# HGRN value rows: token tiles 2 to 7 as three pairs by seven half products

## The chip, the core and the metric

The kernel runs on one core of one Trainium2 chip. The metric is the device time of one execution, in microseconds (us); the less, the better. TensorE does the matrix products, VectorE, ScalarE and GpSimd the work on single elements, SyncE issues most of the transfers. In the rows they are PE (and PEld for its loads of stationary operands), DVE, ACT, POOL and SP.

## What is computed

Two layers of a streaming encoder over 1024 tokens of width 1024, in float32: layer 0 mixes tokens by RWKV-7, layer 1 by HGRN2, and each ends in a mixture of 32 experts. The change lies in the input projection of layer 1:

```python
def hgrn2_mixer(h, lb, w_in, norm_g, w_out):
    ...
    proj = h @ w_in
    q, f_raw, i, g = jnp.split(proj, [HG_FD, 2 * HG_FD, 2 * HG_FD + D], axis=-1)
    ...
    v = i.astype(f32).reshape(B, T, HG_HEADS, HG_DV)
```

Here h is the layer's input after the sum of the experts' rows and an RMS norm, D is 1024 and HG_FD is 512. The value rows v are thus one product of 1024 tokens x 1024 by 1024 x 1024. The other columns of w_in (512 for q, 512 for f, 1024 for g) are called the ring's columns here.

## The kernel before

The stage is `hgrn_project`. It works on 8 token tiles of 128 tokens. Its tensors: `h` (tokens as rows; in the trace trunk_h), `u` (the normed tokens turned, so that the width lies on partitions; trunk_mixed), `wide` (the two halves of 512 value columns of w_in; trunk_early and trunk_late), `key` (two buffers of 128 x 1024 for finished value rows; moe_buffers_out), `ring` (two slots of 256 ring columns; trunk_kept), `scaled` (normed rows before they are turned; moe_x) and 8 banks of PSUM, each 128 x 512.

A tile i passes through four steps, each on its own engine, and every engine takes its work in the order of the code:

- combine: VectorE adds the rows of the token's two experts to h (L3365, two instructions that depend on each other; both inputs lie in SBUF). Tile 0 has a path of its own.
- norm: ScalarE squares and sums, takes the inverse root in two small steps and writes the scaled rows (L3255 to L3263).
- turn: TensorE transposes the tile into banks 0 and 1 in 8 pieces (`turn(i)`, L3208), and VectorE multiplies by the gain on its way to u (L3371, one input in PSUM). This second part sets the semaphore `gained`.
- rows: TensorE multiplies the tile by both halves of `wide` (L3223, 8 products of 128 x 128 by 128 x 512 for each half), with the turn of the next tile between the two halves. VectorE copies both banks to `key` (`evict`, L3349), and ScalarE issues their transfer to DRAM (`keep_rows`, L3248).

VectorE's order for tile i is combine(i), gain(i), evict(i - 1); combine(i + 1) therefore stands behind evict(i - 1), which waits for the products of tile i - 1.

Behind the value rows come the ring's columns, 8 pairs of column tiles. There the kernel already uses Strassen's method (`Seven`): a pair of column tiles by 1024 tokens, with the width split in two, would be 8 half products of 4 matrix instructions each; it is 7 (P1 to P7) with sums before and behind. GpSimd makes the sums of weights (S1 to S4, `add_up_weights`, L163 to L168) and one of the sums of tokens (L3339), VectorE the other three sums of tokens (T1, T2 and T4, L3377 to L3381) and the seven sums behind the products, in place in `key` and two more buffers (L207). The program's matrix instruction on float32 stands as two records in the trace, so a half product is 8 records.

Of the kernel before, what the change touches and what calls it, by code (L numbers as in the profile page):

```python
# [141 lines left out]
class Seven:  # L142
# [2982 lines left out]
def hgrn_project(nc, io, c, d, r, e, room, first, h, u, decays, block):  # L3125

    with Stage(nc, "hproj") as s:
# [21 lines left out]
        pair_pe = s.progress("pair_pe", Seven.STEPS, credit=2)  # L3149
        pair_dve = s.progress("pair_dve", Seven.SUMS, credit=2)  # L3150
# [13 lines left out]
        seven = Seven([psum[:, n, :] for n in (2, 3, 0, 1)], u, factors)  # L3164
        blocks = [r.x_t[:, n * (KT // 2):(n + 1) * (KT // 2), :] for n in range(2)]
        blocks += [r.x[:, n // 2, n % 2 * HALF:(n % 2 + 1) * HALF].rearrange("p (k e) -> p k e", e=P) for n in range(4)]
        rooms = [blocks[0:3], blocks[3:6]]

        @block.sync
        def _(sp):  # L3170
            for b in range(2):
                sp.wait_ge(scattered[b], r.all_scattered(b))
            sp.wait_ge(r.used, last_use(0))
            sp.dma_start(rows[0], by_token[0:P, :, :]).then_inc(r.early_in[0], 16)
            first.load_wide(sp, r.used, 1)
            sp.wait_ge(r.rows_final, 1)
            def keep_trunk(tile):
                sp.dma_start(d.trunk_rows[tile * P:(tile + 1) * P, :], h[:, tile, :]).then_inc(trunk_kept, 16)

            for tile in range(1, TT):  # L3180
                if tile >= 4:
                    sp.wait_ge(combined, 2 * (tile - 3))
                sp.dma_start(rows[tile % 4], by_token[tile * P:(tile + 1) * P, :, :]).then_inc(rows_in[tile % 4], 16)
                if tile >= 4:
                    keep_trunk(tile - 4)
                if tile >= TT - 2:
                    first.load_ring(sp, tile - (TT - 2))
            for tile in range(TT - 4, TT):
                sp.wait_ge(combined, 2 * (tile + 1))
                keep_trunk(tile)  # L3190
            for n in range(2, len(first.columns)):
                sp.wait_ge(pair_pe.sem, pair_pe.after("P4", n - 2))
                first.load_ring(sp, n)
                if n == first.gates:
                    for b in range(2):
                        sp.wait_ge(keys_out[b], 16 * (HG_PAIRS // 2))
                        sp.wait_ge(pair_stored[b], 16 * G_PAIR)
                    for span in range(decays.SPANS):
                        decays.load(sp, d, span)

        @block.tensor
        def _(t):
# [12 lines left out]
            for i in range(TT):  # L3215
                t.wait_ge(gained, i + 1)
                if i >= 2:
                    t.wait_ge(rows_dve, i - 1)
                for a in range(NH):
                    if i == 0:  # L3220
                        t.wait_ge(first.wide_in[a], 16)
                    for k in range(KT):
                        mm = t.matmul(psum[:, 4 + 2 * (i % 2) + a, :], u[:, k, i * P:(i + 1) * P], wide[a][:, k, :],  # L3223
                                      start=(k == 0), stop=(k == KT - 1))
                    if a == 0 and i + 1 < TT:
                        turn(i + 1)
                mm.then_inc(rows_pe, 1)

            pair_pe.open(t)
            for n in range(N_PAIRS):  # L3230
                for name in Seven.STEPS:
                    if name == "P1":
                        t.wait_ge(first.ring_in[n % 2], 16 * (n // 2) + 16)
                    if name == "P6":
                        t.wait_ge(weights_summed, 4 * n + (5 if n else 4))
                        t.wait_ge(tokens_summed, 2)
                    if name == "P7":
                        t.wait_ge(weights_summed, 5)
                    if name == "P4":
                        t.wait_ge(tokens_summed, 3)  # L3240
                    seven.bank_read(t, copied, pair_dve, n, name)
                    seven.product(t, n, name, ring[n % 2], rooms[n % 2]).then_inc(pair_pe.sem, 1)

        @block.scalar
        def _(a):
            def keep_rows(i):
                a.wait_ge(rows_dve, i + 1)
                a.dma_start(d.v_rows[i * P:(i + 1) * P, :], key[i % 2][:]).then_inc(rows_out[i % 2], 16)  # L3248

            a.preload_act_table_set("natural_log_exp_and_others")  # L3250
            for i in range(TT):
# [12 lines left out]
                if i >= 2:  # L3264
                    keep_rows(i - 2)
            for i in range(TT - 2, TT):
                keep_rows(i)

            def copy(n):
                a.wait_ge(pair_pe.sem, pair_pe.after("P1", n))  # L3270
# [58 lines left out]
        def _(g):  # L3329
            g.wait_ge(r.used, last_use(NINTH))  # L3330
            decays.set_zero_rows(g)
            g.wait_ge(turned, TT)
            for n in range(N_PAIRS):
                g.wait_ge(first.ring_in[n % 2], 16 * (n // 2) + 16)
                seven.add_up_weights(g, ring[n % 2], rooms[n % 2], weights_summed, 4 * n + (1 if n else 0))
# [6 lines left out]
        def _(v):  # L3342
# [18 lines left out]
            for i in range(TT):  # L3361
                if i:
                    v.wait_ge(rows_in[i % 4], (i - (i % 4 == 0) * 4) // 4 * 16 + 16)
                for choice in range(2 if i else 0):
# [3 lines left out]
                    if choice == 0:  # L3368
                        v.wait_ge(combined, 2 * i + 1)
                v.wait_ge(turned, i + 1)  # L3370
                v.tensor_tensor(u[:, :, i * P:(i + 1) * P], turn_p, gain, ALU.mult).then_inc(gained, 1)  # L3371
                if i:
                    evict(i - 1)
            t1, t2, _, t4 = factors
            v.wait_ge(gained, TT)
            v.wait_ge(trunk_kept, 16 * TT)
            v.tensor_tensor(t1, seven.of_tokens(0, 1), seven.of_tokens(0, 0), ALU.subtract).then_inc(tokens_summed, 1)  # L3377
            v.wait_ge(tokens_summed, 1)
            v.tensor_tensor(t2, seven.of_tokens(1, 1), t1, ALU.subtract).then_inc(tokens_summed, 1)
            v.wait_ge(tokens_summed, 2)  # L3380
            v.tensor_tensor(t4, seven.of_tokens(1, 0), t2, ALU.subtract).then_inc(tokens_summed, 1)  # L3381
            evict(TT - 1)
            pair_dve.open(v)

            def add_up(n, *whats):
                for what in whats:
# [381 lines left out]
```

## Time and profile before

| | us |
|---|---|
| three timed runs | 2607.48, 2614.66, 2617.32 (median 2614.66) |
| the profiled execution | 2612.05 |
| its span, first to last instruction | 2610.3 |
| TensorE busy, share of the span | 94% |
| mean granted TensorE clock, share of full speed | 0.981 |

Timeline rows read: start (us from the span's start), busy time (us), engine, line, operation, output<-input, shapes, count, and in square brackets the idle time of the engine just before and what ended it. A row with a count stands for that many instructions one behind the other. Ends of matrix instructions are modelled: the next one's start is the better mark, and consecutive rows overlap by some 0.16 us.

### The profile page before, as it was taken

Reading aid. Unit: us, or ns where it says so; the run is one execution under the profiler, and the core shown is the slowest. Engines: PE = TensorE matmul, PEld = TensorE weight load, DVE = VectorE, ACT = ScalarE, POOL = GpSimd, SP = SyncE. Lnnn points to the kernel's source line nnn. Section 1 sums busy time; section 2 is a strip of 40 time slices with the busy share of each in tenths; the row PEclk is TensorE's granted clock in tenths of the full one; section 3 lists DMA queues with packets and bytes.
Section 4 is the critical chain, followed back from the end, with each engine's and each line's share of the span. In section 5 each row is a group of like instructions: output and inputs, shape, how many; then the busy total and the mean of one; then the engine's idle time right before and its main releaser. Section 6 shows DMA issues by size and latency. Waiting matters only on the chain. (4 is left out here: it accounts for less than half of the span.)

```text
span 2610.3 us, 42546 instructions
## 1 busy us (share of the span) xinstructions
PE 2453.6 (94%) x17850; PEld 1268.7 (49%) x17850; DVE 971.7 (37%) x1787; ACT 638.9 (24%) x1156; POOL 442.3 (17%) x455
## 2 busy tenths in 40 slices
PE   6999998888888989999999999998999799999998
PEld 3344444777776544343344344443945443334443
DVE  7335434677775352111111134215843611111114
ACT  4443001566664220000000121311633100000000
POOL 0022521344443001000001003121011100000000
PEclk8999999999999989999999999999999899999999
DMA  3334335333333437999999851261551789999997
GB/s 130 145 129 152 106 118 165 95 90 82 92 100 125 162 120 303 415 426 422 417 426 427 339 213 65 97 193 65 165 185 56 281 332 425 424 417 426 428 427 296
DMA packets 216552, 618.83 MB, mean 237 GB/s; under 512 B 40193, under 2 KB 157058, under 8 KB 189746
## 3 DMA queue, kind: packets, MB, share of 16 engines
q1 hardware_dynamic: 188946, 534.69, 53.5%
q10 hardware_dynamic: 14288, 48.25, 4.7%
q0 software_dynamic: 13136, 33.25, 3.2%
q8 instruction: 140, 2.29, 0.4%
q14 instruction: 42, 0.34, 0.0%
HBM read 540.96 MB, written 89.66 MB: 242 GB/s over the span
## 5 line engine op out<-in xcount | busy, mean ns | idle before, releaser
L2621 PE MATMUL moe_psum<-trunk_late,moe_x_t 128*64 128x512 f32 (+2 forms) x912 | 344.2, 593 | 0.9 <-DVE moe_x_t L2748 0.9
L2580 DVE TENSOR_TENSOR moe_buffers_both<-moe_buffers_both,moe_psum 128x512 f32<-128x512 f32 x46 | 49.9, 1085 | 625.2 <-ACT moe_buffers_both L2794 625.2
L2621 PE MATMUL moe_psum<-trunk_early,moe_x_t 128*64 128x512 f32 (+2 forms) x512 | 215.7, 602 | 2.5 <-ACT moe_x_t L2092 2.5
L2621 PEld LDWEIGHTS moe_psum<-trunk_late,moe_x_t 128*64 128x64 f32 (+2 forms) x912 | 121.4, 151 | 162.3 <-issue 161.2
L2636 POOL DMA_INDIRECT expert_rows<-moe_buffers_out,moe_scatter_row x45 | 45.7, 1016 | 869.6 <-DVE moe_buffers_out L2760 861.3
L2621 PE MATMUL moe_psum<-trunk_mixed,moe_x_t 128*64 128x512 f32 (+2 forms) x448 | 181.9, 593 | 0.0
L2794 ACT ACTIVATE moe_buffers_both<-moe_psum 128x512 f32<-128x512 f32 x46 | 27.5, 597 | 612.6 <-PE moe_psum L2621 612.6
L1934 PE MATMUL moe_psum<-trunk_late,trunk_mixed 128*128 128x512 f32 x384 | 170.4, 597 | 0.0
L2621 PE MATMUL moe_psum<-trunk_kept,moe_x_t 128*128 128x512 f32 (+2 forms) x368 | 147.9, 593 | 0.9 <-DVE moe_x_t L2748 0.9
L1445 ACT ACTIVATE scan_x<-scan_psum 64x256 f32<-64x256 f32 x320 | 121.2, 379 | 53.5 <-PE scan_psum L1519 29.5
L2621 PE MATMUL moe_psum<-trunk_late,moe_buffers_act_t 128*64 128x512 f32 (+2 forms) x304 | 134.2, 594 | 0.0
L1524 PE MATMUL scan_psum<-scan_xp,scan_x 64*64 64x128 f32 (+1 forms) x2048 | 118.8, 261 | 6.0 <-issue 6.0
L1519 PE MATMUL scan_psum<-scan_x,scan_xp 64*64 64x64 f32 x2048 | 92.4, 228 | 29.4 <-ACT scan_x L1445 14.6
L2760 DVE COPY moe_buffers_out<-moe_psum 128x512 f32<-128x512 f32 x45 | 31.1, 692 | 230.1 <-PE moe_psum L2621 230.1
L2621 PEld LDWEIGHTS moe_psum<-trunk_early,moe_x_t 128*64 128x64 f32 (+2 forms) x512 | 74.9, 157 | 84.1 <-issue 80.8
L2621 PE MATMUL moe_psum<-trunk_early,moe_buffers_act_t 128*128 128x512 f32 (+1 forms) x288 | 112.7, 593 | 0.0
L1934 PEld LDWEIGHTS moe_psum<-trunk_late,trunk_mixed 128*128 128x128 f32 x384 | 71.8, 192 | 82.4 <-issue 82.4
L2803 ACT ACTIVATE moe_buffers_out<-moe_psum 128x512 f32<-128x512 f32 x45 | 26.9, 597 | 326.4 <-PE moe_psum L2621 326.4
L1524 PEld LDWEIGHTS scan_psum<-scan_xp,scan_x 64*64 64x64 f32 x2048 | 100.9, 133 | 6.4 <-issue 6.4
L1519 PEld LDWEIGHTS scan_psum<-scan_x,scan_xp 64*64 64x64 f32 x2048 | 77.1, 133 | 47.8 <-ACT scan_x L1445 39.8
L2621 PE MATMUL moe_psum<-trunk_mixed,moe_buffers_act_t 128*64 128x512 f32 (+2 forms) x384 | 99.0, 594 | 0.0
L809 PE MATMUL proj_psum<-front_mix,trunk_late 128*128 128x512 f32 x224 | 97.5, 593 | 0.8 <-ACT trunk_late L966 0.8
(522 smaller groups left out, 4419.8 us busy)
## 6 DMA issues: line engine op xcount, KB each, us to landing
trunk_late<-in_moe_w_in SPq DMA_DIRECT2D x49, 2048.0 KB, 19.7
trunk_early<-in_moe_w_in SPq DMA_DIRECT2D x28, 2048.0 KB, 20.4
trunk_mixed<-in_moe_w_in SPq DMA_DIRECT2D x22, 2048.0 KB, 21.8
trunk_kept<-in_moe_w_in SPq DMA_DIRECT2D x19, 2048.0 KB, 23.0
trunk_mixed<-in_moe_w_out SPq DMA_DIRECT2D x18, 2048.0 KB, 23.9
trunk_early<-in_moe_w_out SPq DMA_DIRECT2D x18, 2048.0 KB, 24.8
trunk_late<-in_moe_w_out SPq DMA_DIRECT2D x15, 2048.0 KB, 21.9
trunk_ninth<-in_moe_w_out SPq DMA_DIRECT2D x10, 2048.0 KB, 22.4
```

Source lines behind the costliest of these rows:

```text
L809: mm = pe.matmul(psum[:, bank + half, :], ring[slot][:, k, part * P:(part + 1) * P], src[:, k, half * HALF:(half + 1) * HALF], start=(k == ...
L1445: back = a.activation(x[j % 2][other[head], half[h], :], slim(X_BANK + h)[own[head]], ACT.Copy)
L1519: square = t.matmul(slim(X_BANK + h)[own[head], at, :], xp_old[other[head], m, 0, :], x_old[other[head], m, :], start=True, stop=True)
L1524: factor = t.matmul(wide(XP_BANK + h)[other[head], at, columns], x_old[other[head], m, :], xp_old[other[head], m].rearrange("p a t -> p (a ...
L1934: mm = t.matmul(psum[:, 2 * (i % 2) + a, :], u[:, k, i * P:(i + 1) * P], w_out[a][:, k, :], start=(k == 0), stop=(k == KT - 1))
L2580: return v.tensor_mul(self.act[:].rearrange("p (k q) -> p k q", k=FF // P), self.silu[:].rearrange(by_row, k=FF // P), self.value_p.rearra ...
L2621: mm = t.matmul(psum[rows, bank + a, :], left[:, k0 + k, rows], weights.units[unit.slot][:, k, a * HALF:(a + 1) * HALF], start=(part != "h ...
L2636: return g.indirect_dma_start(out=d.expert_rows, in_=out, in_offset=None, out_offset=bass.IndirectOffsetOnAxis(ap=rows, axis=0), bounds_ch ...
L2760: v.tensor_copy(e.out[n % 2][:, HALF:D], e.out_p[:, HALF:D]).then_inc(r.kept_out if n == STEPS - 1 else out_high, 1)
L2794: a.activation(e.silu[:], e.gate_p, ACT.Silu).then_inc(silu_ready, 1)
L2803: a.activation(e.out[(n - 1) % 2][:, 0:HALF], e.out_p[:, 0:HALF], ACT.Copy, scale=gate).then_inc(r.kept_out if n == STEPS else out_low, 1)
```

## The change

Tiles 0 and 1 stay as they were. Tiles 2 to 7 become three pairs. In a pair, the 256 tokens take the place that the pair of column tiles has in the ring, and the 512-column halves of `wide` take the place of the tokens. The sums of `wide` (T1 to T4) are made once: T1, T2 and T4 by GpSimd as soon as tile 0 has been turned, T3 by VectorE behind evict(1) and ahead of combine(3). The sums of a pair's tiles (S1 to S4) are made by GpSimd after the gain of the pair's second tile. Products go to six banks (2 to 7), VectorE adds them up in `key` as in the ring, and ScalarE copies P1.

```diff
+class RowsSeven(Seven):
+    STEPS = ["P1", "P2", "P6", "P7", "P5", "P3", "P4"]
+    SUMS = ["U2", "C00", "U3", "C11", "U4", "C01", "C10"]
...
+class ValueRows(RowsSeven):
+    PAIRS = 3
...
+    def add_up_rows(self, g, pair, made):
+        a00, a01, a10, a11 = (self.of_weights(self.slot(pair), k_half, tile) for tile in range(2) for k_half in range(2))
+        s1, s2, s3, s4 = self.rooms
+        g.tensor_tensor(s1, a10, a11, ALU.add).then_inc(made, 1)
+        g.wait_ge(made, 4 * pair + 1)
+        g.tensor_tensor(s2, s1, a00, ALU.subtract).then_inc(made, 1)
+        g.tensor_tensor(s3, a00, a10, ALU.subtract).then_inc(made, 1)
+        g.wait_ge(made, 4 * pair + 3)
+        g.tensor_tensor(s4, a01, s2, ALU.subtract).then_inc(made, 1)
...
         @block.tensor
...
-            for i in range(TT):
+            for i in range(2):
...
+            for n in range(V):
+                for name in RowsSeven.STEPS:
+                    if name == "P1":
+                        t.wait_ge(gained, 2 * n + 3)
+                    if name == "P6":
+                        t.wait_ge(gained, 2 * n + 4)
+                        t.wait_ge(weights_summed, 4 * n + 2)
+                        t.wait_ge(tokens_summed, N_FACTORS)
+                    if name == "P7":
+                        t.wait_ge(weights_summed, 4 * n + 3)
+                    if name == "P3":
+                        t.wait_ge(weights_summed, 4 * n + 4)
+                    if n == 0 and name in ("P6", "P5"):
+                        t.wait_ge(rows_dve, 1 if name == "P6" else 2)
+                    values.bank_read(t, copied, pair_dve, n, name)
+                    values.product(t, n, name).then_inc(pair_pe.sem, 1)
+                    if n == 0 and name == "P1":
+                        turn(3)
+                    if n < V - 1 and name in ("P6", "P5"):
+                        turn(2 * n + (4 if name == "P6" else 5))
...
         @block.gpsimd
...
+            g.wait_ge(turned, 1)
+            for a in range(NH):
+                g.wait_ge(first.wide_in[a], 16)
+            t1, t2 = row_factors
+            g.tensor_tensor(t1, values.of_tokens(0, 1), values.of_tokens(0, 0), ALU.subtract).then_inc(tokens_summed, 1)
+            g.wait_ge(tokens_summed, 1)
+            g.tensor_tensor(t2, values.of_tokens(1, 1), t1, ALU.subtract).then_inc(tokens_summed, 1)
+            g.wait_ge(tokens_summed, 2)
+            for k in range(KT // 2):
+                last_part = g.tensor_tensor(fourth[k], values.of_tokens(1, 0)[:, k, :], t2[:, k, :], ALU.subtract)
+            last_part.then_inc(tokens_summed, 1)
+            for n in range(V):
+                g.wait_ge(gained, 2 * n + 4)
+                if n:
+                    g.wait_ge(pair_pe.sem, pair_pe.after("P3", n - 1))
+                values.add_up_rows(g, n, weights_summed)
...
         @block.vector
...
+            gained_columns(0)
+            for i in range(1, 4):
+                combine_choices(i)
+                gained_columns(i)
+                if i < 3:
+                    evict(i - 1)
+                if i == 2:
+                    v.wait_ge(tokens_summed, N_FACTORS - 1)
+                    v.tensor_tensor(values.factors[2], values.of_tokens(1, 1), values.of_tokens(0, 1),
+                                    ALU.subtract).then_inc(tokens_summed, 1)
+            pair_dve.open(v)
+            for n in range(V):
+                if n < V - 1:
+                    combine_choices(2 * n + 4)
+                    gained_columns(2 * n + 4)
+                    combine_choices(2 * n + 5)
+                add_up_values(n, *RowsSeven.SUMS[0:5])
+                if n < V - 1:
+                    gained_columns(2 * n + 5)
+                add_up_values(n, *RowsSeven.SUMS[5:])
+            t1, t2, _, t4 = factors
...
```

The ring takes the same new order of products and sums, with P2 now second, and its T1 is made behind the last sum of the third pair.

TensorE, from the second half of tile 1 on. Before (L3223 are products of value rows, L3208 turns):

```order
L3223 MATMUL moe_psum<-trunk_late,trunk_mixed 128x512 x8
L3223 MATMUL moe_psum<-trunk_early,trunk_mixed 128x512 x8
L3208 MATMUL moe_psum<-ident,moe_x 128x128 x8
L3223 MATMUL moe_psum<-trunk_late,trunk_mixed 128x512 x8
L3223 MATMUL moe_psum<-trunk_early,trunk_mixed 128x512 x8
```

Now (L3295 as L3223 before, L3282 turns, L272 half products: P1, P2, P6, P7, P5 of the first pair):

```order
L3295 MATMUL moe_psum<-trunk_late,trunk_mixed 128x512 x8
L272 MATMUL moe_psum<-trunk_early,trunk_mixed 128x512 x4
L3282 MATMUL moe_psum<-ident,moe_x 128x128 x8
L272 MATMUL moe_psum<-trunk_early,trunk_mixed 128x512 x4
L272 MATMUL moe_psum<-trunk_ninth,moe_buffers_both 128x512 x4
L3282 MATMUL moe_psum<-ident,moe_x 128x128 x8
L272 MATMUL moe_psum<-trunk_late,moe_buffers_act_t 128x512 x4
L272 MATMUL moe_psum<-trunk_late,moe_buffers_both 128x512 x4
```

The turn of tile 3 stands behind 4 matrix instructions after tile 1, where it stood behind 8.

VectorE, from combine(2) on. Before (L3365 combine, L3371 gain, L3349 evict):

```order
L3365 SCALAR_TENSOR_TENSOR trunk_h<-trunk_late,moe_gates,trunk_h 128x1024 x2
L3371 TENSOR_TENSOR trunk_mixed<-moe_psum,norm_cols 128x8x128
L3349 COPY moe_buffers_out<-moe_psum 128x1024
L3365 SCALAR_TENSOR_TENSOR trunk_h<-trunk_late,moe_gates,trunk_h 128x1024 x2
L3371 TENSOR_TENSOR trunk_mixed<-moe_psum,norm_cols 128x8x128
```

Now (L3495 combine, L3503 gain, L3480 evict, L3525 T3):

```order
L3495 SCALAR_TENSOR_TENSOR trunk_h<-trunk_late,moe_gates,trunk_h 128x1024 x2
L3503 TENSOR_TENSOR trunk_mixed<-moe_psum,norm_cols 128x8x128
L3480 COPY moe_buffers_out<-moe_psum 128x1024
L3525 TENSOR_TENSOR trunk_late<-trunk_late 128x2048
L3495 SCALAR_TENSOR_TENSOR trunk_h<-trunk_late,moe_gates,trunk_h 128x1024 x2
L3503 TENSOR_TENSOR trunk_mixed<-moe_psum,norm_cols 128x8x128
```

T3 stands between evict(1) and combine(3).

GpSimd, behind the two fills that open its part of the stage. Now (L3449 T1, L3451 T2, L3454 T4, L249 to L254 S1 to S4 of the first pair):

```order
L3172 MEMSET trunk_ninth 128x512 x2
L3449 TENSOR_TENSOR trunk_late<-trunk_late,trunk_early 128x2048
L3451 TENSOR_TENSOR trunk_ninth<-trunk_late 128x2048
L3454 TENSOR_TENSOR trunk_late<-trunk_early,trunk_ninth 128x512 x2
L3454 TENSOR_TENSOR trunk_ninth<-trunk_early,trunk_ninth 128x512 x2
L249 TENSOR_TENSOR moe_buffers_both<-trunk_mixed 128x512
L251 TENSOR_TENSOR moe_buffers_both<-moe_buffers_both,trunk_mixed 128x512
```

Before, the fills were followed by the ring's sums of weights, which wait for the last turn.

## Rows read from the trace of the kernel before

**Rows 1.** The page's first part: busy us, share of the span, instructions of each engine.

```profile
PE 2453.6 (94%) x17850; PEld 1268.7 (49%) x17850; DVE 971.7 (37%) x1787; ACT 638.9 (24%) x1156; POOL 442.3 (17%) x455
```

**Rows 2.** By stretch: length, busy us (instructions) of each engine, PEclk, DMA share, GB/s.

```profile
1538.50:1625.80 87.30, 87.30 (x233) 40.21 (x232) 36.08 (x24) 13.97 (x25) 20.02 (x9) 1.00 0.25 92
1625.80:1818.00 192.20, 192.20 (x449) 84.93 (x447) 58.80 (x84) 39.81 (x43) 32.02 (x25) 1.00 0.36 119
```

**Rows 3.** Timeline of TensorE, value rows and the ring's start.

```profile
1503.28 1.97 PE L3208 MATMUL moe_psum<-ident,moe_x 128*128 128x128 f32 x8 [5.46 <-ACT moe_x L3263]
1506.56 9.11 PE L3223 MATMUL moe_psum<-trunk_early,trunk_mixed 128*128 128x512 f32 x16 [1.32 <-DVE trunk_mixed L3371]
1515.99 1.10 PE L3208 MATMUL moe_psum<-ident,moe_x 128*128 128x128 f32 x8 [0.32 <-ACT moe_x L3263]
...
1538.52 7.03 PE L3223 MATMUL moe_psum<-trunk_early,trunk_mixed 128*128 128x512 f32 x16
1545.44 1.09 PE L3208 MATMUL moe_psum<-ident,moe_x 128*128 128x128 f32 x8
1546.37 7.03 PE L3223 MATMUL moe_psum<-trunk_late,trunk_mixed 128*128 128x512 f32 x16
...
1625.82 3.60 PE L198 MATMUL moe_psum<-trunk_mixed,trunk_kept 128*128 128x512 f32 x8
1629.26 3.60 PE L198 MATMUL moe_psum<-trunk_h,moe_x_t 128*128 128x512 f32 x8
```

**Rows 4.** Timeline of VectorE in the same stage.

```profile
1510.41 2.60 DVE L3365 SCALAR_TENSOR_TENSOR trunk_h<-trunk_early,moe_gates,trunk_h 128x1024 f32<-128x1024 f32 x2 [3.90 <-DMA trunk_early<-expert_rows]
...
1538.72 1.23 DVE L3349 COPY moe_buffers_out<-moe_psum 128x1024 f32<-128x1024 f32 x1 [5.64 <-PE moe_psum L3223]
1539.86 2.60 DVE L3365 SCALAR_TENSOR_TENSOR trunk_h<-trunk_late,moe_gates,trunk_h 128x1024 f32<-128x1024 f32 x2
1546.57 1.22 DVE L3371 TENSOR_TENSOR trunk_mixed<-moe_psum,norm_cols 128x1024 f32<-128x1024 f32 x1 [4.11 <-PE moe_psum L3208]
...
1613.43 3.83 DVE L3377 TENSOR_TENSOR trunk_h<-trunk_mixed 128x2048 f32<-128x2048 f32 x1
```

**Rows 5.** Timeline of ScalarE, norm of tile 3.

```profile
1542.49 1.06 ACT L3255 ACTIVATE trunk_late<-trunk_h 128x1024 f32<-128x1024 f32 x1 [11.83 <-DVE trunk_h L3365]
...
1544.24 1.15 ACT L3263 ACTIVATE moe_x<-trunk_h,hproj_inv 128x1024 f32<-128x1024 f32 x1
```

**Rows 6.** Timeline of GpSimd in the stage.

```profile
1505.68 0.99 POOL L3106 MEMSET trunk_ninth<- 128x512 f32 x2 [1.84 <-issue]
1605.47 1.27 POOL L163 TENSOR_TENSOR moe_x_t<-trunk_kept 128x512 f32<-128x512 f32 x1 [98.80 <-PE moe_psum L3208]
...
1610.61 4.51 POOL L3339 TENSOR_TENSOR trunk_h<-trunk_mixed 128x2048 f32<-128x2048 f32 x1
```

**Rows 7.** Timelines of VectorE, then GpSimd, in an earlier stage, 238 to 288 us.

```profile
238.41 1.23 DVE L659 TENSOR_TENSOR proj_out<-proj_out,proj_hid 128x1024 f32<-128x1024 f32 x1 [3.79 <-ACT proj_hid L919]
239.67 2.17 DVE L662 TENSOR_TENSOR trunk_late<-proj_out,trunk_late 128x1024 f32<-128x1024 f32 x1
241.76 0.68 DVE L207 TENSOR_TENSOR proj_out<-proj_out,proj_psum 128x512 f32<-128x512 f32 x1
281.95 4.41 DVE L252 COPY lead_room<-up_incl 128x64 f32<-128x64 f32 x1
...
238.48 2.28 POOL L166 TENSOR_TENSOR trunk_late<-trunk_late 128x512 f32<-128x512 f32 x1
281.76 4.55 POOL L893 TENSOR_TENSOR trunk_late<-front_mix,lead_room 128x2048 f32<-128x2048 f32 x1
```

**Rows 8.** Stretches as in rows 2, around pauses of TensorE.

```profile
429.40:434.90 5.50, 0.02 (x2) 0.02 (x2) 3.85 (x4) 0.49 (x1) 0.49 (x1) 0.73 0.57 182
434.90:438.80 3.90, 3.90 (x58) 3.78 (x60) 0.85 (x2) 1.65 (x3) 0.03 (x1) 0.50 0.41 113
1503.30:1510.60 7.30, 5.98 (x13) 3.40 (x14) 1.41 (x2) 0.00 (x0) 1.53 (x3) 0.50 0.56 195
```

More of the change, by code:

```diff
@@ L207, in sum_up, with __init__, bank_read @@
         return v.tensor_tensor(to, of, self.bank(pair, self.BEHIND[what]), ALU.add)
+class RowsSeven(Seven):
+    STEPS = ["P1", "P2", "P6", "P7", "P5", "P3", "P4"]
+    SUMS = ["U2", "C00", "U3", "C11", "U4", "C01", "C10"]
+    def __init__(self, banks, tokens, factors, ahead):
+        super().__init__(banks, tokens, factors)
+        self.ahead = ahead
+    def bank_read(self, engine, copied, summed, pair, step):
+        n = 7 * pair + self.STEPS.index(step) - len(self.banks)
+        if n < 0:
+            return
+        pair, step = n // 7 + self.ahead, self.STEPS[n % 7]
+        if step == "P1":
+            engine.wait_ge(copied, pair + 1)
+        else:
+            engine.wait_ge(summed.sem, summed.after(self.READ_BY[step], pair))
@@ new lines, with __init__, of_tokens, slot @@
+class ValueRows(RowsSeven):
+    PAIRS = 3
+    def __init__(self, banks, halves, factors, rooms, u):
+        super().__init__(banks, halves, factors, 0)
+        self.rooms, self.u = rooms, u
+    def of_tokens(self, k_half, half):
+        return self.tokens[half][:, k_half * (KT // 2):(k_half + 1) * (KT // 2), :]
+    def slot(self, pair):
+        return self.u[:, :, (2 * pair + 2) * P:(2 * pair + 4) * P]
+    def add_up_rows(self, g, pair, made):
[7 more added lines that the diff above has]
+        g.tensor_tensor(s4, a01, s2, ALU.subtract).then_inc(made, 1)
+    def product(self, t, pair, step):
+        slot = self.slot(pair)
+        s1, s2, s3, s4 = self.rooms
+        t1, t2, t3, t4 = self.factors
+        def rows_of(block):
+            return [block[:, k, :] for k in range(KT // 2)]
+        left, right = {"P1": (self.of_weights(slot, 0, 0), rows_of(self.of_tokens(0, 0))),
+                       "P2": (self.of_weights(slot, 1, 0), rows_of(self.of_tokens(1, 0))),
+                       "P3": (s4, rows_of(self.of_tokens(1, 1))),
+                       "P4": (self.of_weights(slot, 1, 1), t4),
+                       "P5": (s1, rows_of(t1)),
+                       "P6": (s2, rows_of(t2)),
+                       "P7": (s3, rows_of(t3))}[step]
+        for k in range(KT // 2):
+            mm = t.matmul(self.bank(pair, step), left[:, k, :], right[k], start=(k == 0), stop=(k == KT // 2 - 1))
+        return mm
@@ L3263, in _ @@
                 a.activation(scaled[:, i % 2, :], h[:, i, :], ACT.Copy, scale=inv[:, i:i + 1]).then_inc(norm.sem, 1)
-                if i >= 2:
+                if i in (2, 3):
                     keep_rows(i - 2)
-            for i in range(TT - 2, TT):
-                keep_rows(i)
+                if i == 3:
+                    copy_rows(0)
+                if i == 5:
+                    keep_rows(2)
+                    keep_rows(3)
+                if i == 6:
+                    copy_rows(1)
+            keep_rows(4)
+            keep_rows(5)
+            copy_rows(2)
+            keep_rows(6)
+            keep_rows(7)
             def copy(n):
-                a.wait_ge(pair_pe.sem, pair_pe.after("P1", n))
+                a.wait_ge(pair_pe.sem, pair_pe.after("P1", V + n))
                 if n == 0:
@@ L3277, in made @@
             def made(n, tile):
-                a.wait_ge(pair_dve.sem, pair_dve.after(("C01", "C10")[tile], n))
+                a.wait_ge(pair_dve.sem, pair_dve.after(("C01", "C10")[tile], V + n))
                 return outs[n % 2][tile]
@@ L3334, in _ @@
                 g.wait_ge(first.ring_in[n % 2], 16 * (n // 2) + 16)
-                seven.add_up_weights(g, ring[n % 2], rooms[n % 2], weights_summed, 4 * n + (1 if n else 0))
+                if n == 1:
+                    g.wait_ge(pair_pe.sem, pair_pe.after("P3", V - 1))
+                seven.add_up_weights(g, ring[n % 2], rooms[n % 2], weights_summed, 4 * V + 4 * n + (1 if n else 0))
                 if n == 0:
@@ L3360, in _, with combine_choices @@
                                    scalar=r.kept_gate[:, 0:1], op0=ALU.mult, op1=ALU.add).then_inc(combined, 2)
[L3361 to L3364, printed above, removed]
+            def combine_choices(i):
+                v.wait_ge(rows_in[i % 4], (i - (i % 4 == 0) * 4) // 4 * 16 + 16)
+                for choice in range(2):
                     v.scalar_tensor_tensor(out=h[:, i, :], in0=rows[i % 4][:, choice, :], in1=h[:, i, :],
```

83 lines of the change are left out of this document (53 added, 30 removed).

## The prediction, made before the changed kernel had run

> **What bounds the kernel now.** I read the page's shares first: TensorE is busy 94% of the span and no other engine 40% [rows 1], so a change counts where it shortens TensorE's work or makes it wait. Then the stretches of this stage: from 1538.5 us (tile 2 begins) to 1625.8 (the ring begins) TensorE is busy 87.30 of 87.30 us, and through the ring 192.20 of 192.20 [rows 2]. It never waits here. The timelines show why that is close. A tile takes two halves of 6.9 us and a turn of 0.93 (1545.44 to the next start) [rows 3]. The turn of tile 3 needs combine(3) and its norm, and combine(3) starts only behind evict(1): evict at 1538.72, combine at 1539.86 for 2.60 us, norm from 1542.49, scaled rows from 1544.24 for 1.15, and the turn at 1545.44 [rows 3, 4, 5]. That chain is 6.92 us long from tile 1's last product and lies beside just 6.9 us of products. It is hidden with nothing to spare.
>
> **What is saved.** A half product starts every 3.43 us (1625.82 to 1629.26) [rows 3]. Three pairs by 7 in place of 8: 3 x 3.43 = 10.3 us less on TensorE. Five turns lie in this stretch before and after. The rest is what the new order makes TensorE wait.
>
> **Wait 1: the turn of tile 1, behind GpSimd.** GpSimd's T1 starts when its fills end, 1505.68 + 0.99 = 1506.7 [rows 6] (turn 0 is over by then, 1503.28 + 1.97 [rows 3]). A GpSimd sum of this size takes 4.51 us [rows 6], so T1 ends at 1511.2 and T2 follows. In that time, at 1510.41, the expert rows of tile 1 land and VectorE begins combine(1) [rows 4]. The rows show that these two engines exclude each other, instruction by instruction, where VectorE reads two inputs from SBUF and in some copies: GpSimd's L166 (1.27 alone, as L163 shows) begins beside VectorE's L659 and takes 2.28, until 240.76; VectorE's L662, as large as L659 (1.23), takes 2.17 and ends 1.08 after L166; VectorE's T1 at 1613.43 takes 3.83, that is, 1.6 more than it would from GpSimd's end at 1615.12; and a VectorE copy of 64 columns took 4.41 us, from 281.95 to 286.36, beside one GpSimd sum that ended at 286.31 [rows 4, 6, 7]. With one input in PSUM nothing was lost (L207, 0.68 at 241.76) [rows 7]. After each instruction the other engine's turn comes. So here: the first instruction of combine(1) waits until 1511.2, runs 1.3 until 1512.5; T2 takes the place between the two and holds it 4.51, until 1517.0; the second runs until 1518.3. Before, combine(1) ended at 1510.41 + 2.60 = 1513.0. It is 5.3 us late, and so is the turn of tile 1, which set TensorE's pace before (0.32 of waiting at 1515.99 [rows 3]): **+5.3**. Bounds: 0 if a long GpSimd sum lets go in between; +6.7 if the rows land after T2 has begun (the first instruction then waits for T2's end at 1515.8, one piece of T4 comes between, and the second ends at 1519.7).
>
> The Trainium skill, in "SBUF — State Buffer", section "SBUF: two separate sides", says the same and against this change: the port pair that VectorE and GpSimd share is an exclusive lock for a whole instruction, taken by VectorE where it has two SBUF inputs, and the loser blocks. The trace agrees (4.41 us for a 64-column copy). Read as a shared bandwidth instead, the sum would be some 5 us less.
>
> **The clock behind wait 1.** TensorE then stands still for 5.7 us. After pauses of that size the rows show half the clock: 5.5 us at 429.4, then 0.50 for the 3.90 us that follow; 5.46 us at 1497.8, then 0.50 until 1510.6 [rows 3, 8]. 0.50 is 1.2 GHz, 1.00 is 2.4. The first case costs half of 3.9, 1.95 us; the second, 2.08 on the 16 products (9.11 in place of 7.03) and 0.9 on the turn (1.97 for 1.10) [rows 3]. I take **+2.0** (1.0 to 3.2).
>
> **Wait 2: the turn of tile 3.** On TensorE it now stands 3.43 us after tile 1 (P1 alone), not 6.9. On VectorE, T3 has come in ahead of combine(3). GpSimd is idle there: T4 in four pieces of 1.27 [rows 6] from 1518.3 is over at 1523.5, and its next work waits for tile 3. So T3 is not held and costs twice a 1024-column instruction, 2 x 1.23 less an overlap of 0.1, 2.35 (bounds: 2.1, what remains of 3.83 from 1615.1 on, and 3.83, a held one [rows 4, 6]). Chain from tile 1's last product: 0.20 + 1.14 (evict) + 2.35 (T3) + 2.63 (combine) + 2.95 (norm) = 9.27; less P1's 3.43: **+5.8** (5.6 to 7.3).
>
> **Wait 3: P6 of the first pair.** P6 needs S2, GpSimd's second sum after gain(3). Again a pause of 5.8 us, so the turn is slow, 1.87. Then 0.20 + 1.22 for the gain [rows 4]. Then GpSimd's S1 and S2 alternate with the two instructions of combine(4), which VectorE begins at once: 1.25 + 1.27 + 1.25 + 1.27 = 5.0. P6 starts 8.3 us after the turn's start. TensorE alone would need 0.93 + 3.43 = 4.36 at full clock: **+4.0**. P2 at half clock lies inside that (1.87 + 6.86 = 8.7 at most). Bounds: +1.5 (S1 and S2 not held: 1.87 + 0.20 + 1.22 + 2.54 = 5.8) and +4.4 (the 8.7).
>
> **What stays hidden.** Turns 4 and 6 follow P6 and have 3 us to spare. Turns 5 and 7: from P6's end 0.93 + 0.20 + 1.14 + 2.63 + 2.95 = 7.85 us against 0.93 + 2 x 3.43 = 7.80: +0.05 each, as before. S1 to S4 of pairs 2 and 3 start when P3 of the pair before is done and have two products (6.9 us) and more for 2.6; they hold combine(6) for 1.2 us, of the 2.8 it has. VectorE's 21 sums of 0.69 have PSUM inputs and fit beside. The ring's T1 and T2 now come after the third pair's last sum: 0.2 + 0.68 + 1.0 (GpSimd's S4 of the second ring pair) + 2 x 2.3 = 6.5 us, and the ring's P6 starts after P1 and P2, 6.87: nothing (up to +0.9). In the ring's new order P3 needs C00, which stands behind U2; U2 waits for P6, at 10.3 us of a pair of 24, and P3 starts at 17.2. GpSimd's first pair of ring sums is still far ahead. Tail and scan only shift.
>
> **Sum.** -10.3 + 5.3 + 2.0 + 5.8 + 4.0 + 0.2 = **+7.0 us**. Against the profiled execution, 2612.05 + 7 = 2619; that execution lies 2.6 us below the median of the three runs (2614.66), and the mean of all four is 2612.9. I take **2620 us**. Its own range, from the terms' bounds: -10.3 + 5.3 + 1.0 + 5.6 + 1.5 = +3.1 to -10.3 + 6.7 + 3.2 + 7.3 + 4.4 + 1.0 = +12.3, that is 2616 to 2625.
>
> **The rivals.**
> A, *GpSimd doesn't hold combine(1)* (T1 starts later than the rows land, or a waiting VectorE instruction goes ahead of T2). For it: only one of the rows has a GpSimd sum of 4.5 us with a VectorE instruction waiting right behind it, and none has a pair of dependent ones. Against it: in each of these rows the engines alternate. Then waits 2 and 3 and the saving are left: -10.3 + 5.8 + 4.0 = -0.5, 2612; with the clock full after wait 2 as well, down to -3, 2610. No change, or a little faster.
>
> B, *the clock stays low*, on the far side: after both pauses TensorE runs 10 us at half, more than the 7.3 us at 0.50 that ended at 1510.6 [rows 8], and all of it falls on products. Each then costs 5.1 in place of 2.0 and of what wait 3 hides: +3.1 and +1.2 more, and with T2 ahead of both instructions of combine(1) +1.3: 7.0 + 5.6 = +12.6, 2626. It decides over 0.5% when the half clock outlasts the restart by about 10 us. Against it: dense work got its clock back after 3.9 us at 434.9 [rows 8].
>
> C, *it saves what it says*: waits 1 to 3 hidden, -10.3, 2603. It would need combine(3) ready 5.8 us earlier than its chain allows. Even this is under 0.5%.
>
> **How the numbers follow.** 0.5% of 2613 is 13 us, about what a measurement of this kernel can tell from no change; the three runs alone spread over 9.8 us. Forecast 0.66, A 0.16, B 0.12, C and others 0.06. The range takes the forecast's own, A's upper half and B's lower half: 2610 to 2627. Faster by over 0.5%: 0.02, from C and chance. Slower by over 0.5% (above 2626): half of B and a tenth of the forecast, 0.13. Same: 0.85.
>
> **What would show it.** Step by step in the new trace: TensorE idle about 5.7 us before the turn of tile 1, released by ScalarE, and combine(1) 7.9 us long from 1510.4; PEclk 0.50 for 3 to 10 us behind it; TensorE idle 5.8 us before the turn of tile 3; P6 waiting 1 to 3 us on GpSimd; no idle time from there to the end of the ring; the ring starting near 1633 in place of 1625.8. If combine(1) ends by 1514, A is right. If a later turn or any ring product waits over 1 us, what I called hidden was wrong.

## The result and the profile after

| | median us (lowest to highest) | ratio to the kernel before, 95% interval | profiled execution: span |
|---|---|---|---|
| kernel before | 2616.61 (2607.28 to 2623.52) | | 2610.3 |
| changed kernel | 2621.33 (2615.73 to 2631.82) | 1.0031 [1.0022, 1.0040] | 2630.1 |

The change makes the kernel 0.3% slower (0.2% in a second comparison, below): seven products in place of eight cost time here. The page's first part of the changed kernel stands beside [rows 1]:

```profile
PE 2455.9 (93%) x17826; PEld 1270.2 (48%) x17826; DVE 978.4 (37%) x1803; ACT 639.8 (24%) x1159; POOL 465.7 (18%) x473
```

TensorE is busy 2.3 us longer in a span that is 19.8 us longer. Most of that is not the change's: the profiled execution is the longest of 20. By its timeline 1511.1 us passed before the first turn and 991.5 from the ring's start to the end of the span; in the kernel before they are 1503.3 and 984.5, in the eight profiles of the runs below 1497.9 to 1510.8 and 983.9 to 987.6. So I compare one stretch, from the first turn of this stage to the ring's start: 122.54 us before, 127.55 after, **+5.0**. The timeline of TensorE in the changed kernel (start, length, engine, line, operation; in brackets the idle time ahead and what ended it) answers to [rows 3]:

```profile
1511.09 1.97 PE L3282 MATMUL moe_psum<-ident,moe_x 128*128 128x128 f32 x8 [5.45 <-ACT moe_x L3366]
1514.38 9.30 PE L3295 MATMUL moe_psum<-trunk_early,trunk_mixed 128*128 128x512 f32 x16 [1.32 <-DVE trunk_mixed L3503]
1528.44 1.48 PE L3282 MATMUL moe_psum<-ident,moe_x 128*128 128x128 f32 x8 [4.76 <-ACT moe_x L3366]
1529.71 8.38 PE L3295 MATMUL moe_psum<-trunk_late,trunk_mixed 128*128 128x512 f32 x16
...
1544.85 1.09 PE L3282 MATMUL moe_psum<-ident,moe_x 128*128 128x128 f32 x8
...
1552.65 3.60 PE L272 MATMUL moe_psum<-trunk_early,trunk_mixed 128*128 128x512 f32 x8
1561.77 1.97 PE L3282 MATMUL moe_psum<-ident,moe_x 128*128 128x128 f32 x8 [5.52 <-ACT moe_x L3366]
1563.53 5.11 PE L272 MATMUL moe_psum<-trunk_early,trunk_mixed 128*128 128x512 f32 x8
1569.62 3.67 PE L272 MATMUL moe_psum<-trunk_ninth,moe_buffers_both 128*128 128x512 f32 x8 [0.98 <-issue]
1573.13 1.04 PE L3282 MATMUL moe_psum<-ident,moe_x 128*128 128x128 f32 x8
...
1638.64 7.03 PE L198 MATMUL moe_psum<-trunk_mixed,trunk_kept 128*128 128x512 f32 x16
```

Three waits of TensorE are new: 4.76 us ahead of the turn of tile 1 (L3282 at 1528.44; 0.32 before), 5.52 ahead of the turn of tile 3 (1561.77), 0.98 ahead of P6 (1569.62). The slow restarts show as longer rows: the turns take 1.48 and 1.97 in place of 1.09, P2 5.11 in place of 3.60. VectorE and then GpSimd, beside [rows 4, 6]:

```profile
1518.17 7.29 DVE L3495 SCALAR_TENSOR_TENSOR trunk_h<-trunk_early,moe_gates,trunk_h 128x1024 f32<-128x1024 f32 x2 [3.85 <-DMA trunk_early<-expert_rows]
...
1552.85 1.23 DVE L3480 COPY moe_buffers_out<-moe_psum 128x1024 f32<-128x1024 f32 x1 [5.64 <-PE moe_psum L3295]
1553.99 2.28 DVE L3525 TENSOR_TENSOR trunk_late<-trunk_late 128x2048 f32<-128x2048 f32 x1
1556.19 2.60 DVE L3495 SCALAR_TENSOR_TENSOR trunk_h<-trunk_late,moe_gates,trunk_h 128x1024 f32<-128x1024 f32 x2
1563.77 1.22 DVE L3503 TENSOR_TENSOR trunk_mixed<-moe_psum,norm_cols 128x1024 f32<-128x1024 f32 x1 [4.99 <-PE moe_psum L3282]
1564.91 3.48 DVE L3495 SCALAR_TENSOR_TENSOR trunk_h<-trunk_early,moe_gates,trunk_h 128x1024 f32<-128x1024 f32 x2
```

```profile
1513.48 0.99 POOL L3172 MEMSET trunk_ninth<- 128x512 f32 x2 [1.84 <-issue]
1514.43 4.50 POOL L3449 TENSOR_TENSOR trunk_late<-trunk_late,trunk_early 128x2048 f32<-128x2048 f32 x1
1519.02 5.37 POOL L3451 TENSOR_TENSOR trunk_ninth<-trunk_late 128x2048 f32<-128x2048 f32 x1
...
1565.08 2.23 POOL L249 TENSOR_TENSOR moe_buffers_both<-trunk_mixed 128x512 f32<-128x512 f32 x1 [34.81 <-DVE trunk_mixed L3503]
1567.39 2.13 POOL L251 TENSOR_TENSOR moe_buffers_both<-moe_buffers_both,trunk_mixed 128x512 f32<-128x512 f32 x1
1569.48 1.26 POOL L252 TENSOR_TENSOR moe_buffers_act_t<-trunk_mixed 128x512 f32<-128x512 f32 x1
```

combine(1) (1518.17) takes 7.29 us in place of 2.60. Its two instructions, each as a row of its own:

```profile
1518.17 1.84 DVE L3495 SCALAR_TENSOR_TENSOR trunk_h<-trunk_early,moe_gates,trunk_h 128x1024 f32<-128x1024 f32 x1 [3.85 <-DMA trunk_early<-expert_rows]
1520.05 5.41 DVE L3495 SCALAR_TENSOR_TENSOR trunk_h<-trunk_early,moe_gates,trunk_h 128x1024 f32<-128x1024 f32 x1
```

T1 (1514.43 to 1518.93) holds the first, which ends at 1520.01; T2 ends at 1524.39 and the second instruction only behind it, at 1525.46. T2 was held in its turn, by the first instruction: its row reads 5.37 and not T1's 4.50. Ahead of combine(3) (1556.19) stand evict(1) and T3. combine(4) (1564.91) takes 3.48, S1 and S2 2.23 and 2.13, where S3 takes 1.26: again they alternate. The profile names no engine for the wait of P6 (issue), but P6 starts at 1569.62, 0.10 us behind the end of S2 (1569.52). The stretches, as in [rows 2, 8]: the first pause and its restart, the second pause and its restart, from there to the ring, and the ring.

```profile
1523.70:1528.40 4.70, 0.00 (x0) 0.00 (x0) 1.76 (x1) 2.79 (x5) 4.62 (x4) 1.00 0.98 309
1528.40:1532.40 4.00, 3.96 (x12) 2.40 (x13) 1.23 (x1) 0.00 (x0) 1.87 (x2) 0.58 0.82 293
1556.30:1561.70 5.40, 0.00 (x0) 0.00 (x0) 2.45 (x2) 2.78 (x6) 0.00 (x0) 0.82 0.33 64
1561.70:1566.60 4.90, 4.83 (x12) 3.11 (x13) 2.79 (x3) 0.50 (x2) 1.52 (x1) 0.50 1.00 336
1566.60:1638.60 72.00, 71.02 (x189) 32.70 (x188) 27.88 (x31) 12.26 (x22) 27.84 (x20) 1.00 0.21 82
1638.60:1831.07 192.47, 192.47 (x449) 84.93 (x447) 64.48 (x87) 39.81 (x43) 33.69 (x26) 1.00 0.36 119
```

The clock reads 0.58 in the first restart and 0.50 (1.2 GHz) in the second, and 1.00 after it. From the first P6 to the ring's start 69.02 us pass, and 19 half products of 3.43 and four turns of 0.93 are 68.9; in the ring TensorE is busy 192.47 of 192.47 us. What was called hidden is hidden.

### The profile page after: what moved, and what is told of

It is laid out like the page before. It is cut to its first block and busy times, and to the rows that moved or that the text cites. A ratio compares the mean times of both kernels' runs of the same rounds, so it can differ in the third digit from the quotient of the medians.

```text
span 2630.1 us, 42563 instructions
## 1 busy us (share of the span) xinstructions
PE 2455.9 (93%) x17826; PEld 1270.2 (48%) x17826; DVE 978.4 (37%) x1803; ACT 639.8 (24%) x1159; POOL 465.7 (18%) x473
```

## The experiments

My theory: the three waits are there for the causes that the prediction names, and they are all that stands between the change and its 10 us. Six edits of the changed kernel, one of the kernel before, and the changed kernel again. In the table, "stretch" is from the first turn to the ring's start in the profile; the pauses are TensorE's ahead of the turns of tiles 1 and 3 and of the first P6. 0.1% is 2.6 us.

| kernel | stretch us | pauses us | ratio to before, 95% interval |
|---|---|---|---|
| before | 122.54 | 0.32, 0, - | |
| changed | 127.55 | 4.76, 5.52, 0.98 | 1.0031 [1.0022, 1.0040] |
| changed again | 127.52 | 4.94, 5.52, 1.17 | 1.0017 [1.0002, 1.0032] |
| before, with T1 and T2 | 128.72 | 4.82, 0, - | 1.0028 [1.0014, 1.0042] |
| sums late | 121.12 | 0, 5.52, 0.96 | 0.9994 [0.9981, 1.0006] |
| sums in pieces | 123.05 | 1.58, 5.52, 1.76 | 1.0004 [0.9993, 1.0016] |
| T3 later | 125.73 | 4.64, 3.32, 1.64 | 1.0022 [1.0007, 1.0037] |
| combine(3) first | 122.34 | 5.00, 0, 2.45 | 1.0005 [0.9994, 1.0015] |
| both, combine(4) late | 114.59 | 0.26, 0, 2.45 | 0.9971 [0.9959, 0.9983] |
| both | 112.71 | 0.23, 0, 0.63 | 0.9964 [0.9953, 0.9976] |

**The sums alone, in the kernel before.** On GpSimd, ahead of its wait for the last turn:

```diff
             decays.set_zero_rows(g)
+            g.wait_ge(turned, 1)
...
+            g.tensor_tensor(t1, wide[1][:, 0:KT // 2, :], wide[0][:, 0:KT // 2, :], ALU.subtract).then_inc(first_choice, 1)
+            g.wait_ge(first_choice, 3)
+            g.tensor_tensor(t2, wide[1][:, KT // 2:KT, :], t1, ALU.subtract).then_inc(first_choice, 1)
             g.wait_ge(turned, TT)
```

> The kernel before, with T1 and T2 added on GpSimd at the place where the changed kernel makes them (nothing reads them); TensorE's, VectorE's and ScalarE's work is that of before. Theory (these two sums alone make wait 1 and the clock behind it): combine(1) takes about 7.3 us in place of 2.60, TensorE pauses about 4.8 us before the turn of tile 1 (0.32 before), and the half clock adds about 1.7 us behind it; 6 us more than before, 2622 to 2623 us. Rival (the sums cost nothing by themselves; wait 1 comes from another part of the change): combine(1) 2.6 us, 2616 to 2617 us.

Timelines of VectorE, GpSimd and TensorE there:

```profile
1514.50 7.38 DVE L3373 SCALAR_TENSOR_TENSOR trunk_h<-trunk_early,moe_gates,trunk_h 128x1024 f32<-128x1024 f32 x2 [3.62 <-DMA trunk_early<-expert_rows]
```

```profile
1510.85 4.51 POOL L3337 TENSOR_TENSOR trunk_late<-trunk_late,trunk_early 128x2048 f32<-128x2048 f32 x1
1515.43 5.37 POOL L3339 TENSOR_TENSOR trunk_ninth<-trunk_late 128x2048 f32<-128x2048 f32 x1
```

```profile
1524.86 1.71 PE L3208 MATMUL moe_psum<-ident,moe_x 128*128 128x128 f32 x8 [4.82 <-ACT moe_x L3263]
1526.36 8.14 PE L3223 MATMUL moe_psum<-trunk_late,trunk_mixed 128*128 128x512 f32 x16
```

combine(1) takes 7.38 us, TensorE waits 4.82, the turn takes 1.71 (1.10 before) and the half behind it 8.14 (7.03); the stretch is 6.2 us longer, the ratio says 7.3 (3.7 to 11). No data of these sums is read, so it is not a dependency: GpSimd at work is enough. The theory stands, and its rival falls.

**The sums late.** T1 waits for combine(1), T4 for combine(2):

```diff
             g.wait_ge(turned, 1)
+            g.wait_ge(combined, 4)
...
             g.wait_ge(tokens_summed, 2)
+            g.wait_ge(combined, 6)
```

> GpSimd starts T1 only when combine(1) is over, and T4 only when combine(2) is over; nothing else is changed. Theory (GpSimd's sums hold combine(1) instruction by instruction, and the half clock follows the pause): combine(1) takes 2.6 us in place of 7.29; TensorE's pause before the turn of tile 1 falls from 4.76 us to about 0.3; the time from that turn to the turn of tile 2 falls from 16.41 to about 14.8 us, since no half clock follows; the pause before the turn of tile 3 stays at 5.5 us. About 6.3 us less than the changed kernel, so about 2615 us. Rival 1 (combine(1) is late for another reason, its expert rows or the transfers beside it): it still takes or ends as before, 2621 us. Rival 2 (the wait moves on: the later T1 and T2 hold combine(2), which has nothing to spare): the pause before turn 1 goes, and 1 to 2.5 us of it come back before the turn of tile 2, 2616 to 2618 us.

```profile
1504.91 2.60 DVE L3497 SCALAR_TENSOR_TENSOR trunk_h<-trunk_early,moe_gates,trunk_h 128x1024 f32<-128x1024 f32 x2 [3.79 <-DMA trunk_early<-expert_rows]
1511.63 1.23 DVE L3505 TENSOR_TENSOR trunk_mixed<-moe_psum,norm_cols 128x1024 f32<-128x1024 f32 x1 [4.12 <-PE moe_psum L3282]
```

```profile
1507.66 4.53 POOL L3450 TENSOR_TENSOR trunk_late<-trunk_late,trunk_early 128x2048 f32<-128x2048 f32 x1 [6.41 <-issue]
1512.26 4.51 POOL L3452 TENSOR_TENSOR trunk_ninth<-trunk_late 128x2048 f32<-128x2048 f32 x1
```

combine(1) is back at 2.60, T1 and T2 run alone (4.53, 4.51), and the stretch loses 6.43 us of the 6.3 expected. Nothing comes back before the turn of tile 2. The row at 1511.63 is the gain of tile 1, with one input in PSUM: it runs its 1.23 us beside T1 and T2 and neither is held.

**The sums in pieces.** The same sums at the same place, each as four instructions:

```diff
-            g.tensor_tensor(t1, values.of_tokens(0, 1), values.of_tokens(0, 0), ALU.subtract).then_inc(tokens_summed, 1)
+            for k in range(KT // 2):
+                part = g.tensor_tensor(t1[:, k, :], values.of_tokens(0, 1)[:, k, :], values.of_tokens(0, 0)[:, k, :], ALU.subtract)
+            part.then_inc(tokens_summed, 1)
...
```

> The changed kernel with GpSimd's T1 and T2 cut into four instructions of 512 columns each (four of 2048/4), at the same place; the same sums of the same data. Theory (the two engines exclude each other for whole instructions and then take turns): combine(1) waits for one piece at a time, at most 1.3 us each, and takes 3.8 to 5.1 us in place of 7.29; the pause before the turn of tile 1 falls from 4.76 to 1.3 to 2.6 us. 2617 to 2619 us. Rival (the engines share a bandwidth, so only the amount of data counts): combine(1) takes 7.3 us and the pause stays at 4.8 us, 2621 us.

```profile
1511.33 4.46 DVE L3499 SCALAR_TENSOR_TENSOR trunk_h<-trunk_early,moe_gates,trunk_h 128x1024 f32<-128x1024 f32 x2 [3.88 <-DMA trunk_early<-expert_rows]
```

```profile
1507.57 4.93 POOL L3450 TENSOR_TENSOR trunk_late<-trunk_late,trunk_early 128x512 f32<-128x512 f32 x4
1512.59 6.80 POOL L3454 TENSOR_TENSOR trunk_ninth<-trunk_late 128x512 f32<-128x512 f32 x4
```

combine(1) takes 4.46 us and the pause is 1.58. The data are the same and the hold is two fifths, 1.86 us beyond 2.60 in place of 4.69: what counts is the length of one GpSimd instruction, not how much it moves. A shared bandwidth is out. The Trainium skill states it so, in "SBUF — State Buffer", section "SBUF: two separate sides": an exclusive lock for a whole instruction and no split of bandwidth; the trace agrees (7.29 against 4.46 us, and 1.23 for the gain, whose one input is in PSUM).

**T3 later, and combine(3) first.** VectorE's order behind the gain of tile 2, first the one, then the other (the loop is written out, and `third_factor` is T3 with its wait):

```diff
             gained_columns(2)
             evict(1)
-            third_factor()
             combine_choices(3)
+            third_factor()
             gained_columns(3)
```

> The changed kernel with T3 moved behind combine(3) on VectorE; evict(1) stays ahead of combine(3). Theory (of wait 2, T3 makes 2.2 us, evict(1) and the short cover of P1 the rest): the pause before the turn of tile 3 falls from 5.52 to 3.3 us, the rest stays; 2618 to 2619 us, a little less if the shorter pause leaves the clock full. Rival (the turn of tile 3 is late because of its norm on ScalarE or the transfers issued there): the pause stays at 5.5 us, 2621 us.

```diff
             gained_columns(2)
+            combine_choices(3)
             evict(1)
             third_factor()
-            combine_choices(3)
             gained_columns(3)
```

> VectorE makes combine(3) right after the gain of tile 2, then evict(1), then T3; nothing else is changed. Theory (turn 3 was late because evict(1) and T3 stood ahead of combine(3)): no pause before the turn of tile 3 (5.52 us before), and that turn at full clock; P6 of the first pair then waits for GpSimd's S2 about 2.5 us, since combine(4) still alternates with S1 and S2. From the turn of tile 3 to P6 6.9 us in place of 7.85. In all 5.7 + 0.9 = 6.6 us less than the changed kernel, 2615 us. The pause before the turn of tile 1 stays at 4.8 us. Rival (evict(1) and T3, now later, become what is late): P5 or P7 of the first pair waits over 1 us, and the gain is under 4 us, 2618 us or more.

TensorE with T3 later, then with combine(3) first:

```profile
1550.04 1.96 PE L3282 MATMUL moe_psum<-ident,moe_x 128*128 128x128 f32 x8 [3.32 <-ACT moe_x L3366]
1551.79 4.46 PE L272 MATMUL moe_psum<-trunk_early,trunk_mixed 128*128 128x512 f32 x8
1557.88 3.67 PE L272 MATMUL moe_psum<-trunk_ninth,moe_buffers_both 128*128 128x512 f32 x8 [1.64 <-issue]
```

```profile
1552.77 1.04 PE L3282 MATMUL moe_psum<-ident,moe_x 128*128 128x128 f32 x8
1553.64 3.60 PE L272 MATMUL moe_psum<-trunk_early,trunk_mixed 128*128 128x512 f32 x8
1559.69 5.17 PE L272 MATMUL moe_psum<-trunk_ninth,moe_buffers_both 128*128 128x512 f32 x8 [2.45 <-issue]
```

T3 behind combine(3) takes 2.20 of the 5.52 us away, as expected; P6 comes 7.84 us behind the turn's start, as before (7.85). The stretch loses only 1.82, since the restart behind wait 1 was slower in this profile: 16.79 us from the turn of tile 1 to that of tile 2 for 16.41. With combine(3) first the pause is gone and P2 runs at full clock (3.60). Then P6 waits 2.45 us, also as expected, but P6 itself takes 5.17 us, with a granted clock of 0.70 on average (1559.69 to 1564.70): a cost that I had not put in, and why the stretch loses 5.2 us and not 6.6. Neither P5 nor P7 waits.

**Both, without and with combine(4) moved.** The waits on GpSimd and combine(3) first together; then combine(4) between combine(3) and evict(1) as well:

```diff
             combine_choices(3)
+            combine_choices(4)
             evict(1)
...
-                    combine_choices(2 * n + 4)
+                    if n:
+                        combine_choices(2 * n + 4)
```

> As the kernel with both edits, but combine(4) stays behind the gain of tile 3, where it alternates with GpSimd's S1 and S2. Theory (the alternation makes most of wait 3): P6 of the first pair waits about 2.5 us in place of 0.63, with up to 1.7 us of half clock behind it; from the first turn to the ring's start 114.5 to 116.5 us in place of 112.71. Rival (S1 and S2 are late for another reason): P6 waits 0.6 us, 112.7 us.

> Both of the edits before (GpSimd's T1 and T2 behind combine(1), T4 behind combine(2); combine(3) ahead of evict(1) and T3), and combine(4) ahead of evict(1) as well, so that it doesn't alternate with S1 and S2. Theory (the three waits are all that stands between the change and its saving): no pause over 0.5 us before the turns of tiles 1 and 3, P6 of the first pair waits under 1 us; from the first turn to the ring's start 113 to 114 us, against 122.5 in the kernel before and 127.6 in the changed one. 9 us less than the kernel before: 2607 to 2608 us. Rival (something else becomes late when these waits are gone, such as the combine of tile 2 or the ring's sums): over 116 us, less than 6 us gained, 2611 us or more.

GpSimd with both edits and combine(4) moved, then TensorE there, then P6 with combine(4) late:

```profile
1545.12 1.28 POOL L249 TENSOR_TENSOR moe_buffers_both<-trunk_mixed 128x512 f32<-128x512 f32 x1 [11.50 <-DVE trunk_mixed L3505]
1546.47 1.26 POOL L251 TENSOR_TENSOR moe_buffers_both<-moe_buffers_both,trunk_mixed 128x512 f32<-128x512 f32 x1
```

```profile
1516.79 1.10 PE L3282 MATMUL moe_psum<-ident,moe_x 128*128 128x128 f32 x8 [0.23 <-ACT moe_x L3366]
...
1542.74 1.04 PE L3282 MATMUL moe_psum<-ident,moe_x 128*128 128x128 f32 x8
1543.61 3.60 PE L272 MATMUL moe_psum<-trunk_early,trunk_mixed 128*128 128x512 f32 x8
1547.84 3.67 PE L272 MATMUL moe_psum<-trunk_ninth,moe_buffers_both 128*128 128x512 f32 x8 [0.63 <-issue]
```

```profile
1556.33 3.67 PE L272 MATMUL moe_psum<-trunk_ninth,moe_buffers_both 128*128 128x512 f32 x8 [2.45 <-issue]
```

S1 and S2 now take 1.28 and 1.26 in place of 2.23 and 2.13, and P6 waits 0.63 in place of 2.45: 1.82 us of wait 3 is the alternation with combine(4). The stretch is 112.71 us, 9.83 less than before, of 10.3 possible. **This version beats both kernels**: 0.36% less than the kernel before (0.24 to 0.47), 9.4 us.

**The changed kernel again.**

> The changed kernel once more, not edited: a second profile and a second comparison with the kernel before. Theory (the change acts only between the first turn and the ring's start; what the first profile of it shows elsewhere, 7.8 us more ahead of the stage and 7 us more behind the ring, is scatter between executions): from the first turn to the ring's start 127.5 us again, from the ring's start to the end 984 to 987 us as in the six other kernels, ratio to the kernel before 1.0019 (+5 us). Rival (the change also costs 2 to 3 us outside the stage): the lengths ahead of the stage or behind the ring's start are again 3 us or more above the others', ratio 1.003.

The stretch is 127.52 us, the same within 0.03. Ahead of it lie 1503.7 us, and 987.6 from the ring's start on. That is 0.6 above what I had expected, with two of the edits close to it (986.6 and 987.1). The second ratio, 1.0017, is +4.4 us (0.5 to 8.4) and agrees with +5.0; the first, +8.1 (5.8 to 10.5), lies a little above, though the two medians of that comparison, 2621.33 and 2616.61, differ by only 4.7 us. Whether the change costs another us or two outside the stretch is left open. The ring and what follows it are no place for it: from the ring's start to TensorE's first sums of squares in the scan behind it (L1701 in the kernel before, L1767 in the changed one) 261.63 and 261.79 us pass in the two profiles with the old ring, 261.66 and 261.67 in the two of the changed kernel, 261.64 to 261.67 in those of its six edits. Behind that point, as ahead of the first turn, the kernels run the same instructions.

## Why the prediction was right

It named 2620 us, no change that can be told at 0.5%, and a loss of 7 us; measured were 2621.33 and, in the stretch, 5.0. That the time came out so near owes something to two errors that cancel: the sum was 2 us too large, and it was set against 2613 us where the median of the kernel before came out as 2616.61.

| step | forecast us | measured us | how read in the changed kernel |
|---|---|---|---|
| saved | -10.3 | -10.3 | 21 half products in place of 24 |
| wait 1 | +5.3 | +4.64 | turn 0 to turn 1: 17.35 for 12.71 |
| clock behind it | +2.0 | +1.68 | turn 1 to tile 2's first product: 24.21 for 22.53 |
| wait 2 | +5.8 | +5.69 | P1's start to turn 3: 9.12, less 3.43 |
| wait 3 | +4.0 | +3.49 | turn 3 to P6: 7.85, less 4.36 |
| rest, hidden | +0.2 | -0.2 | turns 4 to 7, the ring's start |

- **Wait 1** is right in its mechanism, shown by the sums alone in the kernel before and by the sums late. The order was the one forecast: first instruction, T2, second instruction. It is 0.66 us smaller than I put it, since the three links behind T1's end (first instruction, T2, second instruction) took 1.08, 4.38 and 1.07 us, 6.5 in all, and not 1.3, 4.51 and 1.3, 7.1 in all: combine(1) was over 14.4 us after the first turn's start, not 15.0. The two instructions of combine(1) each end 1.07 or 1.08 us behind what held them, where an unhindered one takes 1.3. [rows 7] had the same, L662 ending 1.08 us after L166; I read the 1.08 there and put 1.3 into the sum.
- **The clock** was taken at 2.0 with bounds 1.0 to 3.2. Rival B needed 10 us of half clock after both pauses; behind both restarts the half products take 3.60 us again (P1 at 1552.65, P7 at 1574.00), and the clock from 1566.60 on reads 1.00.
- **Wait 2** was sized to 0.1 us: T3 took 2.28, evict(1) 1.14 until T3's start. The two reorderings show both parts: 2.20 us go with T3, all of it with evict(1) and T3. (The prediction's reading of VectorE's T1 at 1613.43 was a tenth short: it ends 2.14 us after 1615.12, so 1.69 of its 3.83 us are waiting, not 1.6. The sum doesn't use it.)
- **Wait 3** has the right causes, and the runs take it apart. From the turn of tile 3 to P6 pass 7.85 us in the changed kernel, 6.92 with combine(3) first (1552.77 to 1559.69), where the turn runs at full clock, 5.10 with both (1542.74 to 1547.84), where combine(4) is out of the way too, and 4.36 are the turn and P2. So 0.93 is the slow turn, 1.82 the alternation and 0.74 gain and sums. I was 0.5 too high because S1 and S2 ended 4.5 us after the gain and not 5.0, again with held instructions put at their full length. In the changed kernel little of it shows as waiting (0.98, where I had named 1 to 3), since P2 at a lowered clock (0.70 over its 5.11 us) fills the time.
- **Hidden**: right. No wait stands between the first P6 and the ring's end; the 87.30 us of [rows 2] held 0.33 beyond products and turns, of which 0.1 is left.
- **Rival A** (GpSimd doesn't hold combine(1)) is excluded by 7.29 us. **Rival C** (it saves what it says) was given a small chance, rightly for this kernel; "both" shows that its condition, combine(3) ready some 5.8 us earlier, can be met with two more waits on GpSimd and two of VectorE's calls made earlier.

## What to carry to other kernels

Before work is taken off the busiest engine, write down for each of its waits when the input is ready and how much of its own work covered that: here a tile's turn was covered by 6.9 us of products with nothing to spare. Halving that cover (3.4 us of wait 2) cost less than the 10.3 us saved; together with the new sums in the helpers' queues it cost more. A sum that is put on an idle GpSimd is not free: place it where VectorE has no instruction with two SBUF inputs on the critical chain, or cut it into short instructions. When such a change loses, look at the order on the helpers before giving the idea up: the same seven products with the helpers reordered gained 0.36%.

## What the runs showed of the hardware

- An instruction that waits for the other engine's hold is shown as running: T2 5.37 us for 4.50 of work, combine(1) 7.29 for 2.60, its second instruction alone 5.41 with 1.07 left when T2 had ended. In a timeline such a wait is not idle time; it is seen only by the length against that of an unhindered row.
- The same pause does not always bring the same clock. After 2.45 us P6 took 5.17 us in "combine(3) first" (granted clock 0.70) and 3.67 in "both, combine(4) late" (1.00). After 5.52 us ahead of the turn of tile 3 P2 took 5.11 us in the changed kernel (0.70) and 4.33 in "sums in pieces" (0.83; its row is this):

```profile
1550.41 1.97 PE L3282 MATMUL moe_psum<-ident,moe_x 128*128 128x128 f32 x8 [5.52 <-ACT moe_x L3366]
1552.17 4.33 PE L272 MATMUL moe_psum<-trunk_early,trunk_mixed 128*128 128x512 f32 x8
```

  What decides isn't settled by these runs. That there was an earlier pause doesn't decide it alone: "sums late", with none ahead of the turn of tile 1, has a P2 of 5.14 us after the same 5.52. Pauses of 0.96 to 1.76 us ahead of P6 were followed by a P6 of 3.67 us every time.
- Ten profiles spent 1497.9 to 1511.1 us ahead of this stage on the same instructions. A difference of two profiled spans says little about a change of 5 us. The stretch around the change came out within 0.03 us in the two profiles of the changed kernel, though pieces of it differed more (the pause ahead of the turn of tile 1 read 4.76 and 4.94).
